# Operands of a pair in three steps, a new order of products, and GpSimd waiting for itself

### What does this kernel compute?

```python
h = layer_norm(DEEPNORM_ALPHA * h + mixed @ w_out, ln1_g, ln1_b)
f = jnp.square(jax.nn.relu(h @ w_ff1)) @ w_ff2        # 1,024 -> 4,096 -> 1,024, float32
h = layer_norm(DEEPNORM_ALPHA * h + f, ln2_g, ln2_b)
```

### What was edited?

GpSimd's subtractions wait each for the one before, with a semaphore, in the input units and in the weight parts. The operands of a pair are formed in three steps where there were four: the plain left tiles (now in `n_hi`, `n_lo`), all four sums in one operation (in `m_hi`, `m_lo`), and the negated tile. Within the first down item of a pair of items, product 2 stands ahead of product 1 for the new pair. The sums of the first pair of group 1 are formed in the up pass, in a buffer of their own (`early_sum`, which lies over part of `raw_c`, so that block 6 waits to be loaded), and its low parts at the start of the down pass. All low parts of up items go to VectorE, where two of seven were GpSimd's; VectorE's order around the pairs is new, and so are the units with which copies of weight sums are sent off.

```diff
         t_lo = sb("t_lo", [P, 3, KT // 2, EVEN], F32R, to=up)
+        sums = ExitStack()
+        early_sum = sb("early_sum", [P, 4, EVEN], to=sums)
+        sums.close()
         raw_c = sb("raw_c", [P, 2, PART], to=up)
...
-        DOWN_ORDER = ((0, 3, 1, 2, 4, 5, 6), tuple(range(PRODUCTS)))
-        DOWN_PARTS = (((0, 0), (3, 0), (1, 0), (0, 1), (3, 1), (1, 1)) + tuple((x, g) for x in (2, 4, 5, 6) for g in (0, 1)),
+        DOWN_ORDER = ((0, 3, 2, 1, 4, 5, 6), tuple(range(PRODUCTS)))
+        DOWN_PARTS = (((0, 0), (3, 0), (1, 0), (0, 1), (3, 1), (2, 0), (2, 1), (1, 1)) +
+                      tuple((x, g) for x in (4, 5, 6) for g in (0, 1)),
                       tuple((x, g) for x in range(PRODUCTS) for g in (0, 1)))
...
-        SUM_UNITS = (*range(4, 23), 25, 28, *range(30, 40))
+        SUM_UNITS = (*range(6, 25), 26, 28, *range(30, 40))
         SUM_STEP = PRODUCTS
...
                 return x[1] == 1 or x[0] == 0
-            return x not in (2, 5)
+            return True
         def lo_count(i):
...
+        m_hi_places, m_lo_places = (m.rearrange("p t (s c) -> p (t s) c", s=2) for m in (m_hi[:, :, :], m_lo[:, :, :]))
+
+        def t_places(g, p):
+            return slice(8 * (1 - g) + p, 8 * (1 - g) + p + 7, 2)
+
         def inner(x, g, p):
-            tile = FG * (1 - g) + p
-            if x in (0, 5):
-                side = LEFT if x == 0 else RIGHT
-                return m_hi[:, tile, side], m_lo[:, tile, side]
-            if x in (3, 1):
-                side = LEFT if x == 3 else RIGHT
-                return m_hi[:, tile + 2, side], m_lo[:, tile + 2, side]
-            y = {4: 0, 2: 1, 6: 2}[x]
-            return n_hi[:, y, 2 * g + p, :], n_lo[:, y, 2 * g + p, :]
+            if x in (0, 3, 5):
+                y = {0: 0, 3: 1, 5: 2}[x]
+                return n_hi[:, y, 2 * g + p, :], n_lo[:, y, 2 * g + p, :]
+            y = 8 * (1 - g) + 2 * {1: 0, 4: 1, 2: 2, 6: 3}[x] + p
+            return m_hi_places[:, y, :], m_lo_places[:, y, :]
         SUMMED_PAIRS = 2 + UP_PAIRS - 2
         def parts_of(v):
-            return FG + 4 * min(v, SUMMED_PAIRS) + max(0, v - SUMMED_PAIRS)
+            return FG + 3 * min(v, SUMMED_PAIRS) + max(0, v - SUMMED_PAIRS)
+
+        def sums_of(v):
+            return 4 + 3 * v
         def pair_tiles(v):
...
             return it > 0 and ORDER[it - 1][0] == "down" and ORDER[it - 1][2] == 1
+
+        def pair_sums(v):
+            return (early_sum if v == 0 else t_sum0)[:, :, :]
         def pair_squared(v):
...
                 for i in range(4, ALL_PARTS):
+                    if i == 6:
+                        sp.wait_ge(hid_lo_done, parts_of(1))
                     if i in (8, 10):
...
         def _(pool):
+
+            steps = [0]
+
+            def subtract(lo, raw, hi, sem):
+
+                op = pool.tensor_tensor(lo, raw, hi.bitcast(F32), ALU.subtract)
+                if sem is not None:
+                    return op.then_inc(sem, 1)
+                op.then_inc(pool_stepped, 1)
+                steps[0] += 1
+                pool.wait_ge(pool_stepped, steps[0])
+
             def lo_part(slot, stage, u):
                 pool.wait_ge(hi_done, u - 1)
+                pool.wait_ge(lo_done, u)
                 for a in range(0, KT * P, 2 * P):
                     part = slice(a, a + 2 * P)
-                    op = pool.tensor_tensor(w_lo[:, slot, part], w_raw[:, stage, part],
-                                            w_hi[:, slot, part].bitcast(F32), ALU.subtract)
-                op.then_inc(lo_done, 1)
+                    subtract(w_lo[:, slot, part], w_raw[:, stage, part], w_hi[:, slot, part],
+                             lo_done if a == 6 * P else None)
             pool.memset(eps[:, :], EPS).then_inc(zeroed, 1)
...
                         pool.wait_ge(part_hi, i + 1)
+                        if lo_count(i)[1] > 1:
+                            pool.wait_ge(part_lo, lo_count(i)[1] - 1)
                         for a in range(0, PART, 2 * P):
                             cols = slice(a, a + 2 * P)
-                            op = pool.tensor_tensor(lo[:, cols], src[:, cols], hi[:, cols].bitcast(F32), ALU.subtract)
-                        op.then_inc(part_lo, 1)
+                            subtract(lo[:, cols], src[:, cols], hi[:, cols], part_lo if a else None)
                     n, ahead = divmod(i - 6, SUM_STEP)
...
                 elif kind == "down":
+                    for step in range(3):
+                        pair_high(0, step)
                     act.wait_ge(half_done, HALF0 - 2 * DOWNS)
                     t_high(3, t_sum0, h_hi[:, 0:KT // 2, RIGHT])
-                    pair_high(0, 0)
                     for part in (h_hi, h_lo):
                         act.activation(part[:, KT // 2:KT, RIGHT], part[:, KT // 2:KT, RIGHT].bitcast(F32), ACT.Copy,
                                        scale=-1.0).then_inc(norm1_hi, 1)
-                    pair_high(0, 1)
-                    pair_high(0, 2)
                     part_high(0)
                     part_high(1)
-                    pair_high(0, 3)
+                    for step in range(3):
+                        pair_high(1, step)
                     part_high(2)
                     part_high(3)
-                    for step in range(4):
-                        pair_high(1, step)
                     for i in range(4, RING_PARTS):
...
                 g, p, b = 1 - (v // 2) % 2, v % 2, pair_tiles(v)
-                tile = FG * g + p
                 if v >= SUMMED_PAIRS:
                     act.wait_ge(hid_squared, pair_squared(v))
                     act.activation(h_hi[:, p:p + 3:2, :], b, ACT.Copy).then_inc(hid_hi_done, 1)
                 elif step == 0:
                     act.wait_ge(hid_squared, pair_squared(v))
-                    act.activation(m_hi[:, tile:tile + 3:2, LEFT], b[:, :, LEFT], ACT.Copy).then_inc(hid_hi_done, 1)
-                elif step == 1:
-                    act.wait_ge(t_summed, 4 + 3 * v + 1)
-                    act.activation(m_hi[:, tile + 2, RIGHT], t_sum0[:, 0, :], ACT.Copy).then_inc(hid_hi_done, 1)
+                    act.activation(n_hi[:, 0:2, 2 * (1 - g) + p, :], b[:, :, LEFT], ACT.Copy).then_inc(hid_hi_done, 1)
                 elif step == 2:
-                    act.activation(m_hi[:, tile, RIGHT], b[:, 1, RIGHT], ACT.Copy, scale=-1.0).then_inc(hid_hi_done, 1)
+                    act.activation(n_hi[:, 2, 2 * (1 - g) + p, :], b[:, 1, RIGHT], ACT.Copy,
+                                   scale=-1.0).then_inc(hid_hi_done, 1)
                 else:
-                    act.wait_ge(t_summed, 4 + 3 * v + 3)
-                    act.activation(n_hi[:, :, 2 * (1 - g) + p, :], t_sum0[:, 1:4, :], ACT.Copy).then_inc(hid_hi_done, 1)
+                    act.wait_ge(t_summed, sums_of(v) + 3)
+                    act.activation(m_hi_places[:, t_places(1 - g, p), :], pair_sums(v), ACT.Copy).then_inc(hid_hi_done, 1)
             def rounds():
...
                     for j in range(UPS):
+                        if j == 3:
+                            for step in range(3):
+                                pair_sum(0, step)
                         dve.wait_ge(half_done, (c["tile"] + j) * 2 + 2)
...
                         if m == 0:
+                            dve.wait_ge(norm1_lo, 2 * KT + 3)
+                            for step in range(3):
+                                pair_low(0, step)
+                        if m == 1:
                             t_rest(3, t_sum0, h_hi[:, 0:KT // 2, RIGHT], h_lo[:, 0:KT // 2, RIGHT])
-                        if m == 1:
+                        if m == 2:
                             dve.wait_ge(norm1_lo, 2 * KT + 4)
-                            pair_sum(0, 0)
-                            pair_sum(0, 1)
-                        if m == 2:
-                            pair_sum(0, 2)
-                            pair_low(0, 0)
-                            pair_low(0, 1)
+                            for step in range(3):
+                                pair_sum(1, step)
                         if m == 3:
-                            pair_low(0, 2)
-                            pair_low(0, 3)
-                            part_rest(0)
-                        if m == 4:
-                            pair_sum(1, 0)
-                            pair_sum(1, 1)
-                            pair_sum(1, 2)
-                            part_rest(1)
-                        if m == 5:
                             pair_low(1, 0)
                             pair_low(1, 1)
+                        if m == 4:
+                            pair_low(1, 2)
+                            part_rest(0)
+                        if m == 5:
+                            part_rest(1)
                             part_rest(2)
+                        if m == 6:
                             part_rest(3)
-                        if m == 6:
-                            pair_low(1, 2)
```

(90 more changed lines are left out.)

### Where does the old version spend its time?

One profiled execution on the slowest core, in us unless ns is written; L12 is line 12 of the kernel. 1 busy time (PEld: TensorE's weight loads), 2 busy tenths in 40 slices (PEclk: granted clock), 3 DMA queues, 4 the chain that ended last, 5 costly groups with the idle time before them and its releaser, 6 DMA issues.

```text
span 683.7 us, 14202 instructions
## 1 busy us (share of the span) xinstructions
PE 653.5 (96%) x5371; PEld 624.6 (91%) x5371; DVE 470.1 (69%) x862; ACT 364.0 (53%) x724; POOL 322.5 (47%) x394
## 2 busy tenths in 40 slices
PE   8999999999999999998988989999989999899996
PEld 5998999999998689998987889999989999899995
DVE  7746665577663655769759697659976689857646
ACT  6766666677665533546235463446634475455322
POOL 4554544464564316424464363535545434425327
PEclk9999999999999999999999999999999999999999
DMA  6569876877859937752988789998989985454303
GB/s 228 180 210 275 231 198 170 216 214 184 213 155 328 349 140 243 208 136 71 281 209 217 223 218 283 254 297 243 259 239 272 297 228 174 153 172 155 107 1 132
DMA packets 73371, 142.92 MB, mean 209 GB/s; under 512 B 7508, under 2 KB 22900, under 8 KB 71766
## 3 DMA queue, kind: packets, MB, share of 16 engines
q1 hardware_dynamic: 57734, 112.93, 48.9%
q0 software_dynamic: 8704, 25.17, 21.1%
q10 hardware_dynamic: 6864, 3.90, 1.9%
HBM read 136.37 MB, written 55.93 MB: 281 GB/s over the span
## 4 chain that ended last, share of the span: by engine, by line
PE 58%; DVE 18%; DMA 9%; issue 6%; SPq 4%; ACT 3%; POOL 3%; ACTq 0%; POOLq 0%; DVEq 0%
PE acc L2216 19%; DMA block_sums<-weights 4%; PE acc L2619 4%; DVE w_lo L2019 3%; PE acc L2621 3%; PE acc L2620 3%; POOL w_lo L884 2%; DMA w_raw<-weights 2%; PE s_bank L2648 2%; PE s_bank L2651 2%; PE s_bank L2650 2%; DVE n_lo L2056 2%; DVE m_lo L2049 2%; PE o_bank L2326 2%; SPq L737 1%
## 5 line engine op out<-in xcount | busy, mean ns | idle before, releaser
L884 POOL TENSOR_TENSOR w_lo<-w_raw,w_hi 128x256 fp32r<-128x256 f32 x144 | 116.6, 891 | 113.8 <-ACT w_hi L1013 113.8
L2216 PE MATMUL acc<-h_hi,w_hi 128*128 128x288 f32 (+1 forms) x416 | 128.8, 310 | 1.4 <-DVE h_lo L1515 0.9
L2216 PE MATMUL acc<-h_lo,w_hi 128*128 128x288 f32 (+1 forms) x416 | 119.7, 288 | 0.0
L2216 PE MATMUL acc<-h_hi,w_lo 128*128 128x288 f32 (+1 forms) x416 | 119.6, 288 | 0.0
L982 POOL TENSOR_TENSOR w_lo<-raw_a,w_hi 128x256 fp32r<-128x256 f32 x66 | 60.1, 935 | 77.1 <-ACT w_hi L1397 77.1
L2216 PEld LDWEIGHTS acc<-h_hi,w_hi 128*128 128x128 f32 x416 | 78.7, 189 | 3.8 <-DVE h_lo L1515 2.1
L1397 ACT ACTIVATE w_hi<-raw_a 128x512 fp32r<-128x512 f32 x90 | 56.3, 630 | 45.0 <-PE acc L2621 24.9
L2216 PEld LDWEIGHTS acc<-h_lo,w_hi 128*128 128x128 f32 x416 | 78.7, 189 | 0.3
L2216 PEld LDWEIGHTS acc<-h_hi,w_lo 128*128 128x128 f32 x416 | 78.2, 188 | 0.0
L1013 ACT ACTIVATE w_hi<-w_raw 128x1024 fp32r<-128x1024 f32 x36 | 38.1, 1057 | 39.0 <-DMA w_raw<-weights 28.8
L982 POOL TENSOR_TENSOR w_lo<-w_raw,w_hi 128x256 fp32r<-128x256 f32 x40 | 36.1, 922 | 46.8 <-ACT w_hi L1397 46.8
(11 more groups left out here) (424 smaller groups left out, 2230.2 us busy)
## 6 DMA issues: line engine op xcount, KB each, us to landing
block_sums<-weights SPq DMA_DIRECT2D x48, 512.0 KB, 6.4
w_raw<-weights SPq DMA_DIRECT2D x42, 512.0 KB, 3.8
raw_a<-block_sums SPq DMA_DIRECT2D x53, 256.0 KB, 4.9
block_sums<-weights POOLq DMA_DIRECT2D x24, 512.0 KB, 8.5
block_sums<-block_sums POOLq DMA_DIRECT2D x24, 512.0 KB, 6.5
raw_a<-weights SPq DMA_DIRECT2D x37, 256.0 KB, 4.7
w_raw<-block_sums SPq DMA_DIRECT2D x31, 256.0 KB, 5.2
w_raw<-weights SPq DMA_DIRECT2D x25, 256.0 KB, 4.0
```

Of the source, the lines that this page charges most:

```text
L884: op = pool.tensor_tensor(w_lo[:, slot, part], w_raw[:, stage, part], w_hi[:, slot, part].bitcast(F32), ALU.subtract)
L2216: mm = pe.matmul(out, w[:, slot, cols(k)], x[:, ks[k], halves(hf)], start=(fresh and k == 0 and pas == 0), stop=last)
```

### How long did it take before?

| what | value |
|---|---|
| time, median of 3 | 687.18 us |
| the profiled execution's own time | 685.49 us |
| its span | 683.7 us |
| granted TensorE clock, mean | 0.998 |
| TensorE busy | 653.5 us (96%) |
| VectorE busy | 470.1 us (69%) |
| ScalarE busy | 364.0 us (53%) |
| GpSimd busy | 322.5 us (47%) |
| chain that ended last: TensorE, VectorE, DMA, GpSimd | 58%, 18%, 9%, 3% |
| smaller waits of TensorE in the MLP: first product of the rounds for an eviction, up products for `hid`, down products for `m_lo` | 1.6, 0.9, 0.5 us |

### Did it help?

Slower: a run takes 1.0% more time than it did.

The changed kernel takes 694.6 us (median of 6 runs, 691.88 to 696.57) beside 688.12 us of the kernel before in the same comparison: a ratio of 1.0101, 95% interval 1.0077 to 1.0125. It is slower by 1%.

A forecast was written before the change was run, and what follows sets the result against it. TensorE, busy 96% of the span, was taken to bound the kernel. Waits won of 3.5, 1.5 and 2 us, less 1.5 us of new waits, summed to minus 5.5 us: 681.7 us, between 677 and 687.5.

The forecast's parts named there:

- The step that failed: Down items of the rounds: 3.5 of 4.2 us of waits for low parts and 1.5 of 2.8 for additions won.
- 1.5 us of new waits: TensorE's new waits, place not named: 1.5 us set against all the gains together.
- Its premise that order would help: Burst around a pair: two weight parts come between the pair's steps and sums are wanted one product later, shortening TensorE's waits.
- The total of VectorE: VectorE over the whole run: 18.5 us of extra parts against 11.6 us saved by merging, growth of about 7 us.
- The extra 24 parts: Two low parts in each of 12 up items move from GpSimd to VectorE: 24 times 0.77 us, or 18.5 us.
- Merging two operations: Pair's operations of 1.18 and 1.09 us become one of 1.30 us; 12 pairs save about 11.6 us of VectorE.
- Group 1's sums: Group 1's down pass: first pair's sums leave for the pass before; 2 of 4.2 us of eviction waits won.
- GpSimd's waits: Chains of four subtractions lengthen by perhaps some tenths of a microsecond; GpSimd idles 113.8 us for ScalarE, so nothing counted.
- The way to the other side: Late up products: extra low parts delay bank-releasing additions, 0.4 us in each of 12 up items; 692 us, slower 0.11.

### Why was the prediction wrong?

Forecast were 681.7 us, 5.5 us faster; measured were 694.6 us, slower by 1.01% (interval 0.77 to 1.25%). The main cause is VectorE in the rounds: it comes later than before to the operations that TensorE waits for, and TensorE's waits there grew from 8.4 to 11.4 us. In the trace the rounds take 287.2 us instead of 283.8, 3.5 us more, out of 6.9 us for the whole; kernels that took over one other part of the change but kept the old rounds took 283.7 and 283.9 us there. With the old list of units, without GpSimd's waits and with one weight part formed earlier, the kernel was still 0.69% slower (interval 0.47 to 0.91%); its profile came to the rounds as early as the kernel before and lost 3.5 us in them. The second cause is the list of units after which copies of weight sums are sent off: its lump in the changed kernel's profile is larger (5.0 us), but over all runs it is worth some 0.4%. Which part of the new rounds makes VectorE late (the three steps, the order of products, or the extra low parts) no run separates.

- **The step that failed.** The prediction gave back 3.5 of 4.2 us of waits for low parts and 1.5 of 2.8 us of waits for additions in the down items, since weight parts would now come between the pair's steps, and set 1.5 us of new waits against all gains. Measured: together these two waits went from 7.0 to 5.3 us, 1.7 us instead of 5.0. And the up items that follow an up item, which waited 0.9 us before, now wait 6.1, 5.2 us more. Ahead of their first addition VectorE has the square, three sums, two low parts and three weight parts: 9.0 us in the first round and 8.4 in the next two, instead of 7.0. The sum looked at the one burst, ahead of the down item, and not at the same burst one item earlier.
- **Its premise that order would help** found no support. Moving one weight part ahead of the merged low part turned gaps of 1.28 and 0.33 us into 0.25 and 1.96 (time 694.3 us). Moving the merged low part behind the additions took a 2.0 us wait out of an up item and added 1.7 us to the next down item (694.0 us). Giving two weight parts of each up item back to GpSimd cost more (698.0 us): VectorE was rid of 24 of 132 parts, but the others rose from 0.73 to 0.84 us each in the mean, so that only 5.9 of 96.3 us went. Neither the old four steps with the new split nor the old order of products with the rest of the change was tried.
- **The total of VectorE** was near: growth of about 7 us was forecast, and it is busy 478.3 us instead of 470.1. Its terms were further off. The extra 24 parts cost 16.1 us in the rounds (80.2 to 96.3; forecast 18.5). Merging two operations saved 5.0 us in ten pairs, where 0.97 us a pair, or 9.7, had been reckoned: the merged operation takes 1.58 us and not 1.30, and the mean of 1.09 us for the smaller of the two held one operation of 3.94 us in group 1's down pass; in the rounds it was 0.87.
- **Group 1's sums.** Forecast: 2 us won, as they leave the down pass. TensorE's waits in that stretch indeed fell from 8.2 to 6.6 us. But half of them became one wait of 3.3 us, and a fall of the clock followed, and the stretch is only 0.4 us shorter. With the sums behind the last relu the long wait moved to the next pass (2.9 us, ratio 1.0095).
- **GpSimd's waits** were counted as nothing, because GpSimd idles 113.8 us for ScalarE. Alone in the kernel before they cost 0.33% (0.12 to 0.54%), and 1.4 us of waits for GpSimd's low parts of weights appear. Idle time summed over a run doesn't show that there is slack in the passes of groups 0 and 1, where each low part also releases the buffer of the next load (between 321 and 385 us the loads' queue waited 20.1 us for these low parts before the change). A unit's four subtractions took 3.08 to 3.31 us there and take 3.44 to 3.91.
- **The list of units** wasn't priced at all. One sum of 512 KB is now sent off at 220 us and shares the DMA engines with the pages of values: these land in 7.4 us instead of 4.2, and TensorE waits 3.1 us. With the old list the wait is 0.3 us and the changed kernel takes 690.55 us (ratio 1.0062 instead of 1.0101). Alone in the kernel before the list gave 1.0007 (0.9983 to 1.0030), though its profile shows the wait; its share by itself stays open.
- **The clock** wasn't in the prediction. TensorE is busy 3.9 us longer for the same matmuls: three of the new waits, of 2.0 to 3.3 us, are each followed by 3.4 us at 1.2 GHz, and the profile of the kernel before has no such stretch before its end.
- **The way to the other side** that the prediction named, up items in which VectorE's extra low parts hold up its additions, is the place where the loss came, with 692 us forecast for it and 0.11 as the chance of slower. That the extra low parts are its reason isn't shown: with them given back the kernel was slower still.

### What carries over to other kernels?

When work moves between engines or steps, add up what stands ahead of each release in program order, for every burst and not only the one where the wait was; if the amount before the release grows, a new order may only move the wait, as it did in two runs here. Merging two operations saved half a microsecond a pair here, but it binds the early part to the latest of its inputs, and takes away the choice of what to put off. A few long waits of TensorE can cost more than many short ones of the same sum: here three of 2.0 to 3.3 us had 3.4 us at half the clock behind them, and those of 0.8 to 1.4 us in the rounds none. And an engine's idle total doesn't say that a chain through it has slack: look for the buffer that its last operation releases.

### What did the runs show of the hardware?

- The length of a wait alone didn't decide whether the clock fell. In the changed kernel a gap of 1.97 us (402.94 us) was followed by a fall; without GpSimd's waits the same gap, 1.98 us at 400.08 us, was not; and in the kernel before one of 2.29 us wasn't. The same kernel's six runs differ too: 691.9 to 696.6 us, with mean clocks of 0.983 to 0.989, though not in the same order.
- VectorE's subtraction of 128x512 takes 0.68 us by itself. The three from 399.88 us on took 3.52 us, 1.17 each, while GpSimd subtracted from 396.75 to 401.70 and from 401.94 to 404.00 us. The Trainium skill, "SBUF — State Buffer", section "Who interferes with whom", says that a VectorE instruction with two inputs in SBUF contends with a GpSimd instruction that reads SBUF; the trace agrees. With two parts of each up item given back to GpSimd, VectorE's parts took 878 ns each in the mean instead of 761, and most of what the help should have won was gone; that this contention is the whole reason isn't shown.
- GpSimd's wait for its own last operation costs about 0.12 us: from the start of one subtraction to that of the next it is 0.82 us in the median of the changed kernel, and 0.70 in the kernel before. Four units of four subtractions took 14.67 us in the passes of groups 0 and 1, and 12.76 before.
